# Attention's product of probabilities and values as three passes over high and low parts

### Which function is being tuned?

```python
probs = jax.nn.softmax(jnp.concatenate([logits, sink_col], axis=-1), axis=-1)[..., :-1]
out = jnp.einsum('bnhgqk,bnkhd->bnqhgd', probs.astype(v.dtype), vb)
...
merged = (jax.nn.sigmoid(ga) * (attn @ w_proj_attn[i])
          + jax.nn.sigmoid(gr) * (rnn @ w_proj_rnn[i]))
```

### What does the change do?

ScalarE's copy of the transposed probabilities now writes a high part in fp32r, and VectorE subtracts it from the PSUM source to give a low part. The values of a layer are split likewise, once. The product runs as three passes for each of the two key blocks. The new tiles lie over memory that is free at that time (the low probabilities over `soft`, the high values over the end of `qk`).

```diff
 def mix_values(l, r):
-    pe.wait_ge(s_probs_back, value("probs_back", l, r + 1))
+    pe.wait_ge(s_v_split, value("v_split", l, 2))
+    pe.wait_ge(s_probs_split, value("probs_split", l, r + 1))
     for kb in range(TT):
-        last = nc.tensor.matmul(misc[:, 2, :], v[:, kb, r // TT, :], pT[:, kb, :, :],
-                                start=kb == 0, stop=kb == TT - 1)
+        last = three(misc[:, 2, :], [v_hi[:, kb, r // TT, :], v_lo[:, kb, r // TT, :]],
+                     [pT_hi[:, kb, :, :], pT_lo[:, kb, :, :]], kb == 0, kb == TT - 1)
     last.then_inc(s_mixed, 1)
...
 # ScalarE
 def probs_back(l, r):
     act.wait_ge(s_probs_turned, value("probs_turned", l, r + 1))
-    nc.scalar.copy(pT[:, :, :, :].rearrange("p a g t -> p (a g t)"),
+    nc.scalar.copy(pT_hi[:, :, :, :].rearrange("p a g t -> p (a g t)"),
                    misc[:, 2:4, :].rearrange("p a n -> p (a n)")).then_inc(s_probs_back, 1)
+
+def v_high(l):
+    act.wait_ge(s_qk_turned, value("qk_turned", l, 5))
+    nc.scalar.copy(v_hi[:, :, :, :].rearrange("p t h d -> p (t h d)"),
+                   v[:, :, :, :].rearrange("p t h d -> p (t h d)")).then_inc(s_v_split, 1)
...
         if name == "ga0":
             qk_copies(l, [4])
+            v_high(l)
         if 3 <= i <= 6:
             probs_back(l, i - 3)
...
 # VectorE
+def v_low(l):
+    dve.wait_ge(s_v_split, value("v_split", l, 1))
+    flat = v_lo[:, :, :, :].rearrange("p t h d -> p (t h d)")
+    nc.vector.tensor_tensor(flat, v[:, :, :, :].rearrange("p t h d -> p (t h d)"),
+                            v_hi[:, :, :, :].rearrange("p t h d -> p (t h d)").bitcast(F32),
+                            ALU.subtract).then_inc(s_v_split, 1)
+
+def probs_low(l, r):
+    dve.wait_ge(s_probs_back, value("probs_back", l, r + 1))
+    nc.vector.tensor_tensor(pT_lo[:, :, :, :].rearrange("p a g t -> p (a g t)"),
+                            misc[:, 2:4, :].rearrange("p a n -> p (a n)"),
+                            pT_hi[:, :, :, :].rearrange("p a g t -> p (a g t)").bitcast(F32),
+                            ALU.subtract).then_inc(s_probs_split, 1)
...
         if i + 2 < 2 * RNN_BLOCKS:
             conv(l, i + 2)
         if i == 2:
             softmax_max(l, 0)
         if name == "kv":
             rotate(l)
+        if i == 3:
+            v_low(l)
+        if 3 <= i <= 6:
+            probs_low(l, i - 3)
         if i % 2 == 1:
             scan(l, i // 2)
```

More of the change, by code:

```diff
@@ L244 @@
     rnn_step=4, yr_gelu=1, rnn_hi=2, rnn_ready=2, merge=4, p_turned=1, p_hi=1, p_ready=1,
-    taken=24, gate_base=12, tap_step=36, gelu=12, hidden=12, f_hi=12, f_ready=12, added=2 * TT, ple_step=2,
+    v_split=2, probs_split=ROUNDS, taken=24, gate_base=12, tap_step=36, gelu=12, hidden=12, f_hi=12, f_ready=12, added=2 * TT, ple_step=2,
 )
@@ L283, in hybrid_encoder @@
         lnp = sb("lnp", [P, 2, D])
-        qk = sb("qk", [P, TT, QK_HEADS, HEAD_DIM])
-        v = sb("v", [P, TT, KV_HEADS, HEAD_DIM])
+        qk, qk_at = sb_at("qk", [P, TT, QK_HEADS, HEAD_DIM])
+        v, at = sb_at("v", [P, TT, KV_HEADS, HEAD_DIM])
+        v_hi = again("v_hi", [P, TT, KV_HEADS, HEAD_DIM], F32R, qk_at + 4 * KT * SEQ)
+        v_lo = again("v_lo", [P, TT, KV_HEADS, HEAD_DIM], F32R, at)
         qkT = sb("qkT", [P, QK_HEADS, SEQ])
@@ L294, in hybrid_encoder @@
         gr = xT[:, :, :].rearrange("p (t a) s -> p t (a s)", t=TT)
-        soft = sb("soft", [P, GROUP, SEQ])
-        pT = sb("pT", [P, TT, GROUP, P])
+        soft, soft_at = sb_at("soft", [P, GROUP, SEQ])
+        pT, at = sb_at("pT", [P, TT, GROUP, P])
+        pT_hi = again("pT_hi", [P, TT, GROUP, P], F32R, at)
+        pT_lo = again("pT_lo", [P, TT, GROUP, P], F32R, soft_at)
         scan_in, at = sb_at("scan_in", [P, 2, 4, SEQ])
@@ L352, in hybrid_encoder @@
         s_probs_back = sem("probs_back")
+        s_v_split = sem("v_split")
+        s_probs_split = sem("probs_split")
         s_mixed = sem("mixed")
```

### Where does the old version spend its time?

One profiled execution on the slowest core, in us unless ns is written; L12 is line 12 of the kernel. 1 busy time (PEld: TensorE's weight loads), 2 busy tenths in 40 slices (PEclk: granted clock), 3 DMA queues, 4 the chain that ended last, 5 costly groups with the idle time before them and its releaser, 6 DMA issues.

```text
span 955.8 us, 12485 instructions
## 1 busy us (share of the span) xinstructions
PE 930.9 (97%) x5068; PEld 801.6 (84%) x5068; DVE 725.6 (76%) x971; ACT 577.1 (60%) x729; POOL 1.5 (0%) x9
## 2 busy tenths in 40 slices
PE   4999999999999999999999999999999999999996
PEld 3898888888888888888889988888888888888885
DVE  6768798697868876867867688887878686866855
ACT  3478889954356654546335889987535555645540
POOL 0000000000000000000000000000000000000000
PEclk9999999999999999999999999999999999999999
DMA  8456435575576556555453645445746755655621
GB/s 312 154 170 204 136 111 164 191 258 204 184 228 203 186 180 203 190 178 197 166 187 113 216 142 174 133 156 196 275 141 219 257 176 187 205 180 185 207 93 44
DMA packets 118040, 174.61 MB, mean 183 GB/s; under 512 B 3936, under 2 KB 78944, under 8 KB 117344
## 3 DMA queue, kind: packets, MB, share of 16 engines
q1 hardware_dynamic: 117696, 173.27, 54.5%
q10 hardware_dynamic: 288, 0.56, 0.2%
HBM read 172.76 MB, written 1.05 MB: 182 GB/s over the span
## 4 chain that ended last, share of the span: by engine, by line
PE 83%; DVE 8%; ACT 7%; issue 1%; DMA 1%; SPq 0%; DVEq 0%; ACTq 0%
PE ring L524 13%; PE ring L526 13%; PE ring L525 13%; PE ring L577 9%; PE ring L573 9%; PE ring L576 5%; PE ring L574 5%; PE misc L524 4%; PE misc L525 4%; PE misc L526 4%; DVE sb_w_lo L1161 2%; ACT sb_w_hi L850 2%; PE misc L682 2%; DVE sb_tmp L1381 1%; ACT sb_soft L943 1%
## 5 line engine op out<-in xcount | busy, mean ns | idle before, releaser
L1161 DVE TENSOR_TENSOR sb_w_lo<-sb_raw,sb_w_hi 128x2048 fp32r<-128x2048 f32 (+1 forms) x140 | 299.6, 2151 | 72.4 <-ACT sb_w_hi L850 72.3
L850 ACT CAST sb_w_hi<-sb_raw 128x2048 fp32r<-128x2048 f32 (+1 forms) x140 | 249.8, 1795 | 19.9 <-DMA sb_raw<-in_w_in_dram 5.0
L524 PE MATMUL ring<-sb_w_hi,sb_x_both 128*128 128x512 f32 x304 | 121.9, 401 | 2.1 <-DVE sb_x_both L1281 2.1
L526 PE MATMUL ring<-sb_w_hi,sb_x_both 128*128 128x512 f32 x304 | 119.4, 393 | 0.0
L525 PE MATMUL ring<-sb_w_lo,sb_x_both 128*128 128x512 f32 x304 | 119.4, 393 | 0.0
L577 PE MATMUL ring<-sb_x_both,sb_w_hi 128*128 128x512 f32 x272 | 107.6, 396 | 0.0
L573 PE MATMUL ring<-sb_x_both,sb_w_hi 128*128 128x512 f32 x272 | 107.5, 395 | 0.0
L576 PE MATMUL ring<-sb_x_both,sb_w_lo 128*128 128x256 f32 x272 | 75.7, 278 | 0.0
L574 PE MATMUL ring<-sb_x_both,sb_w_lo 128*128 128x256 f32 x272 | 75.4, 277 | 0.0
L524 PE MATMUL ring<-sb_x_both,sb_w_hi 128*128 128x256 f32 x256 | 73.0, 285 | 0.0
L525 PE MATMUL ring<-sb_x_both,sb_w_hi 128*128 128x256 f32 x256 | 72.4, 283 | 0.0
(11 more groups left out here) (210 smaller groups left out, 2070.3 us busy)
## 6 DMA issues: line engine op xcount, KB each, us to landing
sb_raw<-in_w_in_dram SPq DMA_DIRECT2D x42, 1024.0 KB, 5.2
sb_raw<-in_w_up_dram SPq DMA_DIRECT2D x34, 1024.0 KB, 5.2
sb_raw<-in_w_down_dram SPq DMA_DIRECT2D x18, 1024.0 KB, 4.9
sb_raw<-in_w_proj_attn_dram SPq DMA_DIRECT2D x8, 1024.0 KB, 5.1
sb_raw<-in_w_proj_rnn_dram SPq DMA_DIRECT2D x8, 1024.0 KB, 5.1
sb_hb<-in_w_up_dram SPq DMA_DIRECT2D x8, 1024.0 KB, 5.3
sb_raw<-in_w_out_dram SPq DMA_DIRECT2D x6, 1024.0 KB, 5.6
sb_raw<-in_w_ple_gate_dram SPq DMA_DIRECT2D x6, 1024.0 KB, 5.6
```

Of the source, the lines that this page charges most:

```text
L524: nc.tensor.matmul(dst, lhs[0], rhs[0], start=first, stop=False)
L526: return nc.tensor.matmul(dst, lhs[1], rhs[0], start=False, stop=last)
L850: nc.scalar.copy(hi_at[home][:, 0:size], raw_at[home][:, 0:size]).then_inc(s_hi_part, 1)
L1161: nc.vector.tensor_tensor(lo_at[home][:, 0:size], raw_at[home][:, 0:size], hi_at[home][:, 0:size].bitcast(F32), ALU.subtract).then_inc(s_s ...
```

### What were the times without the change?

| what | value |
| --- | --- |
| time, median of 3 (lowest to highest) | 957.37 us (957.37 to 957.76) |
| the profiled execution: its time, its span | 957.63 us, 955.8 us |
| granted TensorE clock | 0.999 |
| busy: TensorE matmul / weight load | 930.9 us (97%) / 801.6 us (84%) |
| busy: VectorE / ScalarE | 725.6 us (76%) / 577.1 us (60%) |
| chain that ended last | PE 83%, DVE 8%, ACT 7%, issue 1%, DMA 1% |

### Did it help?

Change in run time: +0.71%.

The kernel takes 964.25 us (median of 4, 963.63 to 964.41) against 957.37 us before: 6.88 us more, a ratio of 1.0071 with a 95% interval of 1.0058 to 1.0083. The forecast was 964.4 us. The trace after is of one of these executions, 964.4 us.

The account below looks back on a forecast made before the run. TensorE bounds the whole span, but where the change acts it stalls on VectorE's normalisation. Per layer 3.85 less 0.35, so 3.5 us; two layers 7 us, 957.4 to 964.4 us, range 960.5 to 967.0 us.

Parts of the forecast that it names:

- TensorE's passes win 0.35 us a round: Product of each round: six passes take about 1.38 us against 1.73 us native; only each layer's last round keeps 0.35 us.
- Round 0's two subtractions: Between convolution and scan, on the chain into each layer's first stall: the transposes come 1.85 us later.
- Round 1's subtraction: Pushes the maxima to about 145.1 us, past the exponentials' start at 144.41 us: 0.8 us a layer.
- 3.5 us forecast for each: Net loss per layer: 3.85 us of added delays less 0.35 us kept from the passes.
- Round 2's: VectorE's subtraction in round 2, on the chain into each layer's second stall: costs 1.2 us.
- round 3's nothing: VectorE's subtraction in round 3 of each layer falls into VectorE's idle time, so it adds no delay.
- ScalarE's extra copy: Added copy on ScalarE falls where ScalarE waits for VectorE anyway, so it adds no time.
- The way to the other side: VectorE's splits three items ahead absorb its additions, stalls stay, only shorter passes count: 954.6 us; chance of faster 0.06.

### Why was the prediction right, and where its steps were off?

The kernel became 6.88 us slower (957.37 to 964.25 us) where 7.0 us was forecast, within a range of 960.5 to 967.0 us. The main cause is the one forecast: VectorE's subtractions for the low parts lengthen a chain of VectorE and ScalarE work that ends in TensorE's stalls at the transposes of the probabilities. Those stalls grew from 2.8 to 7.1 us. With the subtractions alone, and the native product kept, the kernel took 966.69 us; with the three passes alone, and no subtraction, 955.89 us, against 957.57 us for the kernel before on the chip that ran both. That the forecast was met within 0.2 us is in part luck: things that it left out added and took away about the same (below).

- **TensorE's passes win 0.35 us a round.** Right: six passes started 0.23 us apart. The native product of one key block shows as two records 0.43 us apart, each about as long as two fp32r passes. The Trainium skill, "FP8 and Floating Point Precision", section "TensorE Precision Notes", says that true FP32 takes four passes through the array. The trace agrees with that: 0.86 us a key block for four, where three take 0.69 us. With the passes alone, rounds 1 and 3 of each layer kept the gain, 1.47 us in all; in rounds 0 and 2 it only lengthened the stalls, from 2.8 to 4.0 us. In the changed kernel only round 3's is left, 0.27 us in layer 1, as its first pass came 0.1 us late.
- **Round 0's two subtractions delay the first stall's end by 1.85 us.** Right, 1.73 and 1.72 us in the two layers. They took 0.60 and 1.14 us on the chain. Moving the 0.60 us one into a VectorE idle of 1.10 us took it off the chain: the kernel took 962.72 us. Its trace is 1.8 us shorter than that of the changed kernel, 1.2 us of it by the move in both layers and some 0.6 us by the clock (below).
- **Round 1's subtraction costs 0.8 us by pushing the maxima past the exponentials' start.** Size about right, mechanism incomplete. Its own figures, 145.1 less 144.41 us, give 0.7 us and not 0.8. In layer 1 the delay was 0.66 us, and two things ended together: the maxima at 614.83 us, and the copy of a product that had waited for its low part and started at 614.38 us; the exponentials started at 614.88 us. With the subtractions alone, for which TensorE does not wait, the maxima alone gave 0.69 us.
- **Round 2's costs 1.2 us, round 3's nothing, ScalarE's extra copy nothing.** Right: 1.11 and 1.12 us for round 2. With the subtraction in round 3 alone the kernel took 956.14 us, 0.25 us over the one without any, which has the copy as well and loses nothing by it.
- **Not in the forecast: TensorE waits at the product for the low part,** 3.0 us in three waits. In round 0 that was mostly harmless, as the stall behind it was about as much shorter: 1.78 us, where the kernel with the subtractions alone, for which TensorE does not wait, idled 2.77 us at the same place.
- **Not in the forecast: the clock.** In layer 0 the transposes and scores behind the first stall ran at 0.50 of full clock and took 1.85 and 2.64 us in place of 1.09 and 1.73 us. Of these 1.67 us some 0.7 us reached the end, as layer 1 has at that place a wait of 0.78 us for the low part of round 1, which layer 0 does not have. That is why layer 0 lost 3.92 us and layer 1 3.23 us (3.5 us forecast for each). The sum came out close by luck: layer 1 fell short by 0.27 us, layer 0 went over by 0.42 us, and the changed kernel entered layer 0's stretch 0.34 us ahead.
- **The way to the other side, that splits made three items ahead absorb VectorE's additions,** did not happen. VectorE was ahead in items, but a round's maxima and normalisation stand in program order behind the additions, and TensorE needed exactly those. The 954.6 us given for this way were also too low, as they counted the shorter passes of all eight rounds in full: with the passes alone the kernel took 955.89 us.

What stays open is which idle stretch brings the lower clock; the length of the stall does not settle it (below). Each kernel has one trace, so how often a drop comes in the other executions is not known either.

### What carries over to other kernels?

Cost an addition on a helper engine at its full length if the chain from it to the busiest engine's next stall has no idle time, and at nothing if it fits in an idle stretch or stands behind the last stall. Here 1.2 us cost 1.1 us in round 2 and 0.1 us in round 3. Time saved on the busiest engine ahead of a stall becomes waiting time (with the shorter passes alone the stalls grew from 2.8 to 4.0 us), so look for the stall before adding up savings. An addition of 0.6 us is worth placing by the timeline: moved a few instructions ahead, into 1.1 us of idle time, it was free.

### What did the runs show of the hardware?

Stalls of a microsecond or two can bring the lower clock, or not. In the changed kernel the first stall of either layer lasted 1.78 us and followed the same instructions; after the one in layer 0 the clock fell from 1.00 (2.4 GHz) to 0.50 (1.2 GHz) for some 3 us, after the one in layer 1 it stayed:

```profile
603.66 1.09 PE L688 MATMUL misc<-sb_ident,sb_soft 128*128 128x128 f32 x8 [1.78 <-DVE sb_soft L1374]
```

With the 0.60 us subtraction moved away, the stall in layer 0 was again 1.78 us and the clock stayed. With the subtractions alone a stall of 2.77 us in layer 0 left the clock at 1.00, one of 2.12 us behind it brought it down, and in layer 1 one of 2.77 us did. The Trainium skill, "TensorE: Matmul & The Clock Gate", section "What's actually happening", gives the clock gate two levels, 1.2 and 2.4 GHz. The trace agrees: whole stretches stand at 0.50 or 1.00, and the values between (0.72, 0.58) are those of stretches with a change in them. One such drop cost 0.7 us in layer 0 of the changed kernel, and 1.5 and 0.8 us in the kernel with the subtractions alone.
